# Router by token tile, tokens kept once in fp32, fp32 gather products, gate posts moved

## The diff under test

- ScalarE casts one weight unit less ahead of the modulation. It modulates tiles 0 and 1, casts a unit, modulates tile 2, and takes the turned tokens into one fp32 tile H_tok; the third unit's cast comes after. The copies into H_hi and h_full and VectorE's differences into H_lo are gone, and the HBM table is stored from H_tok.
- TensorE makes logits and the turn back tile by tile, with the four gate posts between them.
- A gather makes one fp32 product for each token tile and half instead of two fp32r products. Gather 0 uses banks 6 and 7, and each half of the rows is turned once that half is copied. The register loads of the route come ahead of turning them.
- VectorE reads all four posts before it chooses, and the first token tile's norm rows move into expert 0. ScalarE no longer waits for the table's store before the experts.

```diff
-        H_tok = [place(f"H_{x}", [P, TILES, D], F32R, R_H, o * KB) for x, o in (("hi", 0), ("lo", 12))]
+        H_tok = place("H_tok", [P, TILES, D], F32, R_H, 0)
-        h_full = place("h_full", [P, TILES, D], F32, R_P, 0)
@@ TensorE
-            mod_post(MOD_LAST[0], (0,))
-
-
-            pe.wait_ge(sem("rtr_in"), 32)
-            turn_x(3, (1,))
-            for i in range(TILES):
+            def logits(i):
+
                 pe.wait_ge(sem("hf_ready"), 3 * 2 * TILES + 2 * i + 2)
-                if i == 1:
-                    turn_x(3, (2,))
                 for k in range(KD):
                     last = mm(ps[:, 6, i * N_EXP:(i + 1) * N_EXP], hfT[:, k, i * P:(i + 1) * P], rtr_w[:, k, :],
                               start=k == 0, stop=k == KD - 1)
-            last.then_inc(sem("logits_out"), 1)
-
-            for n in range(2 * TILES):
-                i, q = n // 2, n % 2
-                for k in range(4):
-                    last = nc.tensor.transpose(ps[:, n, k * P:(k + 1) * P],
-                                               hfT[:, 4 * q + k, i * P:(i + 1) * P], ident)
-                last.then_inc(sem("Ht_turned"), 1)
+                if i == TILES - 1:
+                    last.then_inc(sem("logits_out"), 1)
+
+            def turn_back(i):
+
+                for q in (0, 1):
+                    for k in range(4):
+                        last = nc.tensor.transpose(ps[:, 2 * i + q, k * P:(k + 1) * P],
+                                                   hfT[:, 4 * q + k, i * P:(i + 1) * P], ident)
+                    last.then_inc(sem("Ht_turned"), 1)
+
+            pe.wait_ge(sem("rtr_in"), 32)
+            turn_x(3, (1,))
+            mod_post(MOD_LAST[0], (0,))
+            logits(0), turn_back(0)
+            turn_x(3, (2,))
+            mod_post(MOD_LAST[0], (1,))
+            logits(1)
+            mod_post(MOD_LAST[1], (0,))
+            turn_back(1)
+            mod_post(MOD_LAST[1], (1,))
+            logits(2), turn_back(2)
...
-            mod_post(MOD_LAST[0], (1,))
-            pe.wait_ge(sem("Ht_hi"), 2 * TILES)
-            pe.wait_ge(sem("Ht_lo"), 2 * TILES)
             pe.wait_ge(sem("h_in"), 2 * TILES)
+            pe.wait_ge(sem("post_done"), MOD_POSTS[-1])
...
-                    for x in (0, 1):
-                        for i in range(TILES):
-                            last = mm(ps[:, bank + half, :], sel[:, i, :], H_tok[x][:, i, cols],
-                                      start=x + i == 0, stop=x == 1 and i == TILES - 1)
+                    for i in range(TILES):
+                        last = mm(ps[:, bank + half, :], sel[:, i, :].bitcast(F32), H_tok[:, i, cols],
+                                  start=i == 0, stop=i == TILES - 1)
...
-                    pe.wait_ge(sem("g_in"), g * 2 + 2)
+                    pe.wait_ge(sem("g_in"), g * 2 + (half + 1))
...
-            gather(0, 4)
-            mod_post(MOD_LAST[1], (0,))
-            turn_rows(0, 4, g_rows)
-            mod_post(MOD_LAST[1], (1,))
+            gather(0, 6)
             pe.wait_ge(sem("counts_ready"), 1)
             route = Routed(pe, mybir.EngineType.PE, "pe")
-            pe.wait_ge(sem("post_done"), MOD_POSTS[-1])
+            turn_rows(0, 6, g_rows)
@@ ScalarE
-            for u in range(4):
+            def tokens_in(i):
+
+                for q in (0, 1):
+                    act.wait_ge(sem("Ht_turned"), 2 * i + q + 1)
+                    nc.scalar.copy(H_tok[:, i, q * 512:(q + 1) * 512], ps[:, 2 * i + q, :]).then_inc(sem("h_in"), 1)
+
+            for u in range(3):
                 split(U_OUT1 + u)
+            act.wait_ge(sem("folded"), 3)
+            modulate(3, 6, 7, dst=hfT, tiles=(0, 1))
+            split(U_MOE, 1)
+            modulate(3, 6, 7, dst=hfT, tiles=(2,))
+            for i in range(TILES):
+                tokens_in(i)
+            act.wait_ge(sem("h_in"), 2 * TILES)
+            act.dma_start(h_dram.rearrange("(i p) n -> p i n", p=P), H_tok[:, :, :]).then_inc(sem("h_landed"), 16)
             split(U_MOE)
-            act.wait_ge(sem("folded"), 3)
-            modulate(3, 6, 7, dst=hfT)
-            for n in range(2 * TILES):
-                i, q = n // 2, n % 2
-                act.wait_ge(sem("Ht_turned"), n + 1)
-                nc.scalar.copy(H_tok[0][:, i, q * 512:(q + 1) * 512], ps[:, n, :]).then_inc(sem("Ht_hi"), 1)
-            for n in range(2 * TILES):
-                i, q = n // 2, n % 2
-                act.wait_ge(sem("Ht_lo"), n + 1)
-                nc.scalar.copy(h_full[:, i, q * 512:(q + 1) * 512], ps[:, n, :]).then_inc(sem("h_in"), 1)
-            act.wait_ge(sem("h_in"), 2 * TILES)
-            act.dma_start(h_dram.rearrange("(i p) n -> p i n", p=P), h_full[:, :, :]).then_inc(sem("h_landed"), 16)
...
-            rows_in(0, 4, g_rows)
-            gathered_hi(0, 4, 0)
-            act.wait_ge(sem("h_landed"), 16)
+            rows_in(0, 6, g_rows)
+            gathered_hi(0, 6, 0)
@@ VectorE
-            split(U_MOE)
             mod_out(MOD_LAST[0], (0,))
-            full_rows(2, 0)
+            split(U_MOE, 1)
+            mod_out(MOD_LAST[0], (1,))
+            mod_out(MOD_LAST[1])
...
-            for n in range(2 * TILES):
-                i, q = n // 2, n % 2
-                dve.wait_ge(sem("Ht_hi"), n + 1)
-                tt(H_tok[1][:, i, q * 512:(q + 1) * 512], ps[:, n, :],
-                   H_tok[0][:, i, q * 512:(q + 1) * 512].bitcast(F32), ALU.subtract).then_inc(sem("Ht_lo"), 1)
...
-            mod_out(MOD_LAST[0], (1,))
...
-            mod_out(MOD_LAST[1])
-            gathered_lo(0, 4, 0)
+            split(U_MOE)
+            gathered_lo(0, 6, 0)
...
-                    if e == 0 and 1 <= u < TILES:
-                        full_rows(2, u)
+                    if e == 0 and 1 <= u <= TILES:
+                        full_rows(2, u - 1)
```

More of the change, by code:

```diff
@@ L1524, in modulations, with modulate @@
                     mod_copy(g)
-            def modulate(norm, shift, scale, dst=None, after_first=lambda: None):
-                for n in range(2 * TILES):
+            def modulate(norm, shift, scale, dst=None, after_first=lambda: None, tiles=range(TILES)):
+                for n in range(2 * tiles[0], 2 * tiles[-1] + 2):
                     i, half = n // 2, n % 2
```

## What the kernel has to compute

```python
x = layer_norm(ALPHA * x + gate * short_conv(h))         # norm 2
h = x * (1 + scale) + shift                              # input of router and experts
logits = h @ router_w + router_b                         # (384, 8), fp32
top_val, top_idx = lax.top_k(logits, 2)
wts = softmax(top_val)
y = sum_e combine[:, e] * ((silu(h @ exp_gate[e]) * (h @ exp_up[e])) @ exp_down[e])   # FF 2816
x = layer_norm(ALPHA * x + gate * y)
```

## Baseline

| | |
|---|---|
| median of 3 runs | 1773.29 us |
| profiled execution, its own time | 1771.65 us |
| its span | 1769.8 us |
| TensorE matmul busy | 1627.9 us (92%) |
| VectorE busy | 1210.1 us (68%) |
| ScalarE busy | 953.5 us (54%) |
| share of TensorE in the chain that ended last | 72% |
| last modulation of hfT to first product of expert 0 | 832.4 to 874.25 us |

### One profiled run, no edit

The page is one execution under the profiler, slowest core; times in us unless marked ns, Lnnn a source line. Parts: engine busy times, 40 slices in busy tenths (PEclk is TensorE's granted clock), DMA queues, the critical chain, the costliest instruction groups (busy, mean ns, idle before and its releaser), DMA issues.

```text
span 1769.8 us, 20506 instructions
## 1 busy us (share of the span) xinstructions
PE 1627.9 (92%) x7789; PEld 1329.1 (75%) x7789; DVE 1210.1 (68%) x1502; ACT 953.5 (54%) x1282; POOL 83.4 (5%) x98
## 2 busy tenths in 40 slices
PE   5879999899999998999898979999999999999990
PEld 4767777678777787887686768878777878878780
DVE  5565447755333546646575759989898989898985
ACT  5754255253222324223444437787777778777871
POOL 1003300110000000000000000000000000000002
PEclk9989999899999999999899989999999999999995
DMA  9643226368454335684265659999999999999983
GB/s 325 208 144 119 72 72 229 108 223 324 142 180 164 119 95 167 215 296 132 90 214 190 216 186 350 385 364 375 371 368 355 378 365 382 368 373 368 386 327 119
DMA packets 205239, 436.53 MB, mean 247 GB/s; under 512 B 13391, under 2 KB 46778, under 8 KB 205114
## 3 DMA queue, kind: packets, MB, share of 16 engines
q1 hardware_dynamic: 195050, 398.20, 63.7%
q0 software_dynamic: 8368, 30.42, 5.1%
q10 hardware_dynamic: 1696, 6.29, 0.9%
HBM read 426.59 MB, written 20.86 MB: 253 GB/s over the span
## 4 chain that ended last, share of the span: by engine, by line
PE 72%; DVE 10%; DMA 8%; ACT 5%; issue 3%; POOL 1%; SPq 0%; ACTq 0%; DVEq 0%; POOLq 0%
PE ps L545 21%; PE ps L547 19%; PE ps L546 19%; DVE w_lo L464 5%; DMA raw<-in_exp_up 3%; DMA raw<-in_exp_gate 2%; ACT w_hi L458 2%; PE ps L551 2%; PE ps L552 2%; PE ps L1236 2%; PE ps L768 1%; PE ps L752 1%; ACT hf L1542 1%; DMA raw<-in_w_mod 1%; PE ps L753 1%
## 5 line engine op out<-in xcount | busy, mean ns | idle before, releaser
L464 DVE TENSOR_TENSOR w_lo<-raw,w_hi 128x1024 fp32r<-128x1024 f32 (+1 forms) x716 | 843.8, 1215 | 250.9 <-ACT w_hi L458 244.1
L458 ACT CAST w_hi<-raw 128x1024 fp32r<-128x1024 f32 (+1 forms) x716 | 725.8, 1047 | 324.7 <-PE ps L547 169.7
L545 PE MATMUL ps<-w_hi,gT_hi 128*128 128x512 f32 x704 | 281.7, 400 | 15.5 <-issue 6.3
L547 PE MATMUL ps<-w_hi,gT_lo 128*128 128x512 f32 x704 | 275.7, 392 | 0.0
L546 PE MATMUL ps<-w_lo,gT_hi 128*128 128x512 f32 x704 | 275.2, 391 | 0.0
L545 PE MATMUL ps<-w_hi,prodT_hi 128*128 128x512 f32 x484 | 195.5, 404 | 12.9 <-DVE prod_exp L2313 7.8
L547 PE MATMUL ps<-w_hi,prodT_lo 128*128 128x512 f32 x484 | 191.1, 395 | 0.0
L546 PE MATMUL ps<-w_lo,prodT_hi 128*128 128x512 f32 x484 | 190.6, 394 | 0.0
L545 PE MATMUL ps<-w_hi,hT_hi 128*128 128x512 f32 (+2 forms) x456 | 177.9, 390 | 9.5 <-DVE hT_lo L1960 6.8
L547 PE MATMUL ps<-w_hi,hT_lo 128*128 128x512 f32 (+2 forms) x456 | 169.4, 372 | 0.0
L546 PE MATMUL ps<-w_lo,hT_hi 128*128 128x512 f32 (+2 forms) x456 | 169.1, 371 | 0.0
(11 more groups left out here) (383 smaller groups left out, 1885.0 us busy)
## 6 DMA issues: line engine op xcount, KB each, us to landing
raw<-in_exp_gate SPq DMA_DIRECT2D x176, 512.0 KB, 5.7
raw<-in_exp_up SPq DMA_DIRECT2D x176, 512.0 KB, 5.7
raw<-in_exp_down SPq DMA_DIRECT2D x176, 512.0 KB, 5.4
raw<-in_w_mod SPq DMA_DIRECT2D x52, 512.0 KB, 5.6
w_column<-in_w_mod SPq DMA_DIRECT2D x44, 512.0 KB, 5.9
y_rows<-in_exp_up POOLq DMA_DIRECT2D x8, 1536.0 KB, 27.9
raw<-in_w_in_conv SPq DMA_DIRECT2D x24, 512.0 KB, 4.8
raw<-in_ffn_gate SPq DMA_DIRECT2D x22, 512.0 KB, 4.7
```

What stands on the lines that cost most here:

```text
L458: nc.scalar.copy(w_hi[:, s, cols], raw[:, n % RAW, cols]).then_inc(sem("w_hi_ready"), 1)
L464: nc.vector.tensor_tensor(w_lo[:, s, cols], raw[:, n % RAW, cols], w_hi[:, s, cols].bitcast(F32), ALU.subtract).then_inc(sem("w_ready"), 1)
L545: nc.tensor.matmul(out, a[0], b[0], start=start, stop=False)
L547: return nc.tensor.matmul(out, a[1], b[0], start=False, stop=stop)
```

## Forecast, written ahead of the run

It took the waits through TensorE and the engines feeding it, not weight traffic, as the bound before expert 0; terms -2.7, -2.8, +2.2, -2.3 and +2.1 summed to -3.5 us, forecasting 1769.6 us, range 1764.5 to 1775.0.

## On the chip

Change in run time: +0.40%.

The changed kernel takes 1781.03 us (median of 14 runs, 1777.28 to 1786.25) against 1773.47 us (14 runs, 1770.03 to 1777.98): ratio 1.0040, 95% interval 1.0028 to 1.0052, which is 7.1 us slower (5.0 to 9.2, the ratio less one times 1773.47). Its profiled execution took 1782.40 us, its span is 1780.5 us.

A forecast was written before the change was run, and what follows sets the result against it.

The forecast's parts named there:

- a sum of -3.5 us before expert 0: Between the last output product and expert 0, five changes were to add up to -3.5 us.
- with the logits taken tile by tile they should end near 844: Logits ahead of the experts: end near 844 instead of 846.70, -2.7 us.
- The modulation did start earlier: ScalarE before the logits: tile 0, turned before 828, no longer waits for the weight cast; part of the -2.7 us.
- The first was put at 5.2 us: First gather: six fp32 products at 0.86 us make 5.2 us against 3.05, +2.2 us.
- The second was put at 7.2: Second gather, after an idle TensorE: 7.2 us in fp32 against 5.08, +2.1 us.
- From the logits' end to the first gather: Of 8.4 us, choosing, ranks and posm with selectors remain; H_lo differences and h_full copies go, -2.8 us.
- From the first gather's end to the second's start: Of 8.3 us, two posts and a gate-sum wait go; 4.7 us of issue around the branch stay, -2.3 us.
- Norm rows moved into expert 0: Expert 0: one pair of norm rows, 2.4 us of VectorE, should hide behind TensorE.
- The strongest way named to the other side: Before expert 0: thinner work ahead leaves both fp32 gathers wholly at the lower clock, 10.3 us each, time 1778.8 us.
- a slower kernel: Whole kernel: slower had chance 0.09, against 0.50 for faster by over 0.2% and 0.41 for within 0.2%.

## Review

### Why the prediction was wrong

Forecast were 1769.6 us and a sum of -3.5 us before expert 0. Measured were 1781.03 us, 7.1 us slower than before by the ratio, and +8.0 us in that stretch, which runs from the first tile's normalisation to expert 0's first product. (The 1773.29 us of the three runs known then, less 3.5, is 1769.8, and with both gathers at 10.3 us the same sum gives 1778.0, not 1778.8; both slips are small.)

- **Main cause, first half: the gate posts came to stand ahead of the logits, held by a transfer that had been hidden.** The change puts the four posts, fp32 products that spread the last gate's sums over the partitions, between the tiles' logits, and each post waits for VectorE's read of the one before. The first read needs the gate bias, which GpSimd asks for at 835.34 and which lands after 4.5 us. Before, four w_lo pieces on VectorE covered it. Afterwards VectorE stood for 3.7 us and TensorE for 2.9, and the three posts behind that wait took 5.2 us of the chain, for the most part at the lower clock, at which the logits had run before as well. With the posts and their reads put back where they had been (and gather 0 in its old banks), the kernel took 1776.64 us (ratio to before 1.0007 in place of 1.0040), and the logits ended 6.5 us earlier. With only the transfer issued some 4.6 us earlier, it took 1775.39 us (1.0006), and the stretch before expert 0 shrank by 7.8 us; part of that is the clock, which stayed at the upper level there.
- **Main cause, second half: fp32 gathers.** The two gathers, which pick expert 0's rows by products, went from 3.05 and 5.08 to 8.10 and 8.41 us, +8.4. With 12 fp32r products each in their place the kernel took 1775.27 us (ratio 0.9999). With these and the early transfer together it took 1766.48 us (0.9953): the losses are separate, and what is left of the change is a gain. These two kernels leave the low part of the tokens out, so they show what the fp32 products cost and do not give the same precision.
- **The step that failed: "with the logits taken tile by tile they should end near 844".** They ended at 852.6, 8.6 us off. The modulation did start earlier (827.40 instead of 832.4), as said. But the sum put the posts moved between the tiles at nothing and never asked what the first read waits for; that the bias is asked for at 835.3 stood in the trace before. The step needed two things, neither of them named. With the posts out of the way but the clock at 0.50, the logits ended 20.7 us after the first normalisation, which is 846.1 on the scale of before, a gain of 0.6 us. With the transfer early and the clock at 1.00 they ended after 19.2 us, which is 844.6.
- **The mis-sized term: the gathers.** The first was put at 5.2 us, six fp32 products at 0.86 us each, and took 8.10, as the clock had fallen ahead of it (0.52 over its first 5.6 us). Put alone into the kernel before, it took 5.39 us at a granted clock of 1.00. The second was put at 7.2 and took 8.41. Together 4.1 us too little.
- **What held.** From the logits' end to the first gather 6.0 us passed instead of 8.4 (forecast 5.6). From the first gather's end to the second's start it was 4.9 instead of 8.3 us (forecast 6.0). Norm rows moved into expert 0 left no mark in the chain.
- The sum of the parts, after less before: logits +5.9, to the first gather -2.4, first gather +5.05, between -3.35, second gather +3.3, behind it -0.4; together +8.1.
- **The strongest way named to the other side, both gathers wholly at the lower clock and 1778.8 us, was half of the truth.** They ran there for most of their length, and a slower kernel had a chance of 0.09. The posts and the transfer were in no scenario.

The Trainium skill, in FP8 and Floating Point Precision, section TensorE Precision Notes, says that true FP32 takes four passes through the array, and in TensorE: Matmul & The Clock Gate, section "Wait — 56ns, not 53.3ns?", that a matmul of 512 columns starts every 426.7 ns at the lower clock and every 215.7 ns at the upper. As an estimate, four passes are then 1.71 and 0.86 us. The traces agree: in the changed kernel's gathers the weight loads of one fp32 product's two records lie 0.86 us apart at 0.50 granted (1.71 us a product), and at 1.00 a product takes 0.86 us.

What stays open is why the clock fell. In the two kernels with the early transfer the grant stayed at 1.00 from the third tile's turn to the end of the logits. In the four kernels with the logits by tile and the transfer late (the changed one, with fp32r gathers, with the posts put back, and with both) it fell: in three during that turn, also in the two in which no post stood between the logits and TensorE did not wait for the transfer, and in the fourth about 1 us after the turn, while TensorE waited for the transfer. TensorE's work up to that turn was the same in all six, with the same idle microsecond ahead of it. Of the 8.0 us between the ends of the logits after the change and with the early transfer, 3.35 are the later start of the second post (0.5 of it a slower turn) and 4.6 are the same instructions after it at the lower clock. That the early transfer keeps the clock up is not explained, but the timed runs show it too: over the whole span the granted clock has a mean of 0.966 in the 12 and the 7 timed runs of the two kernels with it, and of 0.962 to 0.964 in those of every other kernel. The early transfer was not tried in the kernel before, so how much of its gain only undoes a loss of the change and how much is a gain of its own is not shown; the posts put back alone, with the clock low, brought the logits' end forward by 6.5 of the 8.0 us.

### What to carry to other kernels

When work of a waiting engine is moved into a gap of another, follow each moved piece to its last operand: a transfer that nobody waited for sets the time once the work that covered it has gone. Check the place of its issue in the trace before the move, and issue it as soon as its buffer is free. Trading two fp32r products for one fp32 product saves casts but costs array time (5.39 us in place of 3.05 with TensorE's work ahead of it unchanged). In a stretch where the granted clock changes, price it at both levels: the same six products took 8.10 us in the changed order. The same holds for a forecast of any moved piece: say at which level it is priced, and read there what the kernel before was granted.

### What the runs showed of the hardware

- An fp32 product of 512 columns is kept as two records. It took 0.86 us at a granted clock of 1.00 and 1.71 us at 0.50.
- 16 logit records of 8 columns took 1.70 us at 1.00 and 3.21 us at 0.50: even products this small follow the array's clock.
- The same six fp32 products took 5.39 us behind 24 transposes, the ranks and a post, with TensorE idle for 0.7 us ahead of them, and 8.10 us behind 8 transposes and the ranks, with 1.9 and 1.6 us idle around the ranks. Which of these differences counts was not tried.
- A 512 KB transfer of one row broadcast to 128 partitions landed 3.7 to 5.0 us after it was issued, in the eight profiles.
